# Gated recurrence of a decoder layer: levels 0 to 5 in a compact tile of 32x32 diagonal blocks, keys grown on GpSimd, and a pair's tail spread over the next pair's levels

## What was changed

Levels 0 to 5 only need the diagonal 32x32 blocks of the score matrix. The new kernel multiplies just these: sixteen 32x32 products a chunk and level (four heads, four blocks) instead of four of 128x128, each written to the partitions of its block, so that the bank holds a tile of 128x(4x32), and VectorE multiplies, then copies by mask, 128 columns instead of 512 into a compact tile `C`. Level 6 multiplies the two 32x32 blocks beside the diagonal, level 7 the one 64x64 block; neither is masked, and ScalarE copies them, and the blocks of `C`, into `A`, whose rest is zeroed once. GpSimd grows the keys of levels 1 to 7 while VectorE grows the queries. The tail of a pair is cut into pieces that each engine runs between the levels of the next pair (of the last chunk for the last pair). `Q` and `K` have four buffers for that. The loops are unrolled. For the last chunk, the nine masked copies of its keys (`KZ`) have three buffers in turn, and six of the copies come between the advances of the states.

```diff
+        def grow_keys(c, l):
+            p, b = c // 2, c % 2
+            half = 1 << (l - 1)
+            m = HGH * (128 >> l)
+            pool.wait_ge(lv_full[b], 8 * p + l + 1)
+            pool.wait_ge(q_grown[b], 8 * p + l)
+            if l >= 2:
+                pool.wait_ge(k_grown[b], 7 * p + l - 1)
+            tt = TL[l - 1][:, b].rearrange("p (m two) -> p m two", two=2)
+            kk = K[:, c % 4].rearrange("p (m two x) -> p m two x", two=2, x=half)
+            pool.tensor_tensor(kk[:, :, 0], kk[:, :, 0], tt[:, :, 1:2].to_broadcast([128, m, half]), ALU.mult).then_inc(k_grown[b], 1)
...
+        for p in range(PAIRS):
+            for l in range(1, LV + 1):
+                for b in range(2):
+                    grow_keys(2 * p + b, l)
...
+        def near(c, n=128):
+
             for h in range(HGH):
-                ins = pe.matmul(PS[0:n, b, 128 * h:128 * h + n], K[:, b, 128 * h:128 * h + n], Q[:, b, 128 * h:128 * h + n],
-                                start=True, stop=True)
...
+                for g, m in groups(n):
+                    at = 128 * h + g
+                    ins = pe.matmul(PS[g:g + m, c % 2, 32 * h:32 * h + m], K[:, c % 4, at:at + m], Q[:, c % 4, at:at + m], start=True, stop=True)
+            ins.then_inc(lv_full[c % 2], 1)
...
+        def level(c, l):
+            p, b, s = c // 2, c % 2, c % 4
+            if l == 0:
+                pe.wait_ge(in_ready, c + 1)
+                if p:
+                    pe.wait_ge(seven_out, 2 * (p - 1) + b + 1)
+            else:
+                pe.wait_ge(q_grown[b], 8 * p + l)
+                if l > 1:
+                    pe.wait_ge(k_grown[b], 7 * p + l - 1)
+                if l < 6:
+                    pe.wait_ge(taken[b], 6 * p + l)
+            if l < 6:
+                near(c)
+            elif l == 6:
+                if p:
+                    pe.wait_ge(six_out, 2 * p)
+                for h in range(HGH):
+                    for g in (0, 64):
+                        at = 128 * h + g
+                        ins = pe.matmul(PS[g:g + 32, 7, 128 * b + 32 * h:128 * b + 32 * (h + 1)], K[:, s, at:at + 32], Q[:, s, at + 32:at + 64],
+                                        start=True, stop=True, skip_group_check=True)
+                ins.then_inc(lv_full[b], 1)
+            else:
+                pe.wait_ge(taken[b], 6 * p + 6)
+                for h in range(HGH):
+                    at = 128 * h
+                    ins = pe.matmul(PS[0:64, b, 64 * h:64 * (h + 1)], K[:, s, at:at + 64], Q[:, s, at + 64:at + 128], start=True, stop=True)
+                ins.then_inc(lv_full[b], 1)
...
+        def tail(c, l):
+
+            if l == 0:
+                turn_k(c)
+                turn_k(c + 1)
+            if l == 1:
+                outputs(c)
+            if l == 3:
+                outputs(c + 1)
+            if l == 4:
+                turn_out(c)
+
+        for p in range(PAIRS):
             for l in range(LV + 1):
                 for b in range(2):
...
+                    level(2 * p + b, l)
+                if p:
+                    tail(2 * (p - 1), l)
+                    if l == 6:
+                        turn_out(2 * p - 1)
...
+        for p in range(PAIRS):
+            c = 2 * p
+            if p:
+                keep_k(c - 2)
+                keep_k(c - 1)
+                for x in (c - 2, c - 1):
+                    squares(x)
+                    root(x)
+            bring(c + 2, 128 if c + 2 < FULL else LAST)
+            if c + 3 < FULL:
+                bring(c + 3)
+            if p:
+                keep_out(c - 2)
+            if p == 0:
+                act.wait_ge(zeroed, 4)
             for b in range(2):
...
+                act.wait_ge(taken[b], 6 * p + 6)
+                if p:
+                    act.wait_ge(o_full, c - 1 + b)
+                for g, m in groups(128):
+                    act.copy(A[g:g + m, b, :, g:g + m], c3(C[g:g + m, b]))
             for b in range(2):
...
+                act.wait_ge(lv_full[b], 8 * p + 7)
             for b in range(2):
...
+                for g in (0, 64):
+                    ins = act.copy(A[g:g + 32, b, :, g + 32:g + 64], c3(PS[g:g + 32, 7, 128 * b:128 * (b + 1)]))
+                ins.then_inc(six_out, 1)
+            if p:
+                keep_out(c - 1)
             for b in range(2):
...
+                act.wait_ge(lv_full[b], 8 * p + 8)
+                act.copy(A[0:64, b, :, 64:128], PS[0:64, b, 0:256].rearrange("p (h t) -> p h t", h=HGH)).then_inc(seven_out, 1)
...
-                r = only or n
-                dve.copy_predicated(a[0:r, :, 0:r], masks[0:r, l - 1, :, 0:r], p[0:r, :, 0:r]).then_inc(lv_used[b], 1)
+                r, w = only or n, only or 32
+                dve.copy_predicated(a[0:r, :, 0:w], masks[0:r, l - 1, :, 0:w], p[0:r, :, 0:w]).then_inc(taken[b], 1)
...
+            dve.wait_ge(q_grown[b], 8 * p + l)
+            half, m = 1 << (l - 1), HGH * (128 >> l)
+            tt = TL[l - 1][:, b].rearrange("p (m two) -> p m two", two=2)
+            qq = Q[:, c % 4].rearrange("p (m two x) -> p m two x", two=2, x=half)
+            dve.tensor_tensor(TL[l][:, b] if l < LV else total[:, c % 4], tt[:, :, 0], tt[:, :, 1], ALU.mult)
+            dve.tensor_tensor(qq[:, :, 1], qq[:, :, 1], tt[:, :, 0:1].to_broadcast([128, m, half]), ALU.mult).then_inc(q_grown[b], 1)
...
+        def tail(c, l):
+
+            if l == 1:
+                advance(c)
+            if l == 2:
+                mean(c)
+            if l == 3:
+                finish(c)
+                advance(c + 1)
+            if l == 4:
+                mean(c + 1)
...
+        for p in range(PAIRS):
             for l in range(LV + 1):
                 for b in range(2):
...
+                    if l < 6:
+                        if l == 0 and p:
+                            dve.wait_ge(seven_out, 2 * (p - 1) + b + 1)
+                        take_level(b, l, 8 * p + l + 1)
+                    else:
+                        dve.wait_ge(lv_full[b], 8 * p + l + 1)
+                    grow(2 * p + b, l)
+                if p:
+                    tail(2 * p - 2, l)
+                    if l == 5:
+                        finish(2 * p - 1)
...
+        def keys(b):
+            if b >= 3:
+                dve.wait_ge(u_full, FULL + b - 2)
+            dve.tensor_scalar(KZ[0:n, b % 3], KR[0:n, 0], bmask[0:n, b:b + 1], None, ALU.mult).then_inc(kz_ready, 1)
+
+        for b in range(3):
+            keys(b)
...
```

More of the change, by code:

```diff
@@ L1095, in stage_recurrence @@
     mark = arena.at
-    LV = 7
+    LV, LC = 7, 5
     FULL = NT - 1
+    PAIRS = FULL // 2
     NB = 1 + SAMPLES
-    Q, K, A = arena.take(2, HGH * 128), arena.take(2, HGH * 128), arena.take(2, HGH * 128)
-    TL = [arena.take(2, HGH * (128 >> l)) for l in range(LV + 1)]
+    Q, K = arena.take(4, HGH * 128), arena.take(4, HGH * 128)
+    TL = [arena.take(2, HGH * (128 >> l)) for l in range(LV)]
+    total = arena.take(4, HGH)
+    C = arena.take(2, HGH * 32)
+    A = arena.take(2, HGH, 128)
+    AL = arena.take(HGH, LAST)
     KR = arena.take(2, HGH * 128)
@@ L1105, in stage_recurrence @@
     carrier = arena.take(18)
-    mask_words = arena.take(LV * HGH * 128 // 4).bitcast(I32)
-    masks = mask_words.bitcast(mybir.dt.uint8).rearrange("p (l h t) -> p l h t", l=LV, h=HGH)
+    mask_words = arena.take(LC * HGH * 32 // 4).bitcast(I32)
+    masks = mask_words.bitcast(mybir.dt.uint8).rearrange("p (l h t) -> p l h t", l=LC, h=HGH)
     samp = arena.take(SAMPLES, HGH, HGD)
     QZ = arena.take(HGH, NB, LAST)
-    KZ = arena.take(NB, HGH * 128)
+    KZ = arena.take(3, HGH * 128)
     bmask = arena.take(NB)
-    eye = arena.take(HGH, 128)
-    consts, samp_in, state_zero, qz_zero, qz_ready = sem("r_consts"), sem("r_samp"), sem("r_s0"), sem("r_qz0"), sem("r_qz")
-    in_ready = [sem("r_in0"), sem("r_in1")]
+    eye = arena.take(HGH, 32)
+    consts, samp_in, zeroed, qz_ready = sem("r_consts"), sem("r_samp"), sem("r_s0"), sem("r_qz")
+    in_ready = sem("r_in")
     lv_full = [sem("r_lf0"), sem("r_lf1")]
-    lv_used = [sem("r_lu0"), sem("r_lu1")]
-    grown = [sem("r_g0"), sem("r_g1")]
+    taken = [sem("r_lu0"), sem("r_lu1")]
+    q_grown = [sem("r_g0"), sem("r_g1")]
+    k_grown = [sem("r_k0"), sem("r_k1")]
+    six_out, seven_out, a_ready = sem("r_six"), sem("r_sev"), sem("r_a")
     partial = sem("r_part")
@@ L1124, in h3, with c3, groups @@
         return v.rearrange("p (h t) -> p h t", h=HGH)[:, :, 0:n]
+    def c3(v):
+        return v.rearrange("p (h t) -> p h t", h=HGH)
+    def groups(n):
+        return [(32 * g, min(32, n - 32 * g)) for g in range(-(-n // 32))]
     block = S.block()
@@ L1140, in _ @@
     def _(pool):
[L1141 to L1145, removed]
+        pool.memset(state.rearrange("p h v -> p (h v)"), 0.0).then_inc(zeroed, 1)
+        pool.memset(A.rearrange("p b h t -> p (b h t)"), 0.0).then_inc(zeroed, 1)
+        pool.memset(AL.rearrange("p h t -> p (h t)"), 0.0).then_inc(zeroed, 1)
```

(197 more changed lines are left out.)

53 lines of the change are left out of this document (13 added, 40 removed).

## The computation

```python
def hgrn_chunk(S0, q, k, v, log_f):
    '''S_t = diag(f_t) S_{t-1} + k_t v_t^T (k_t = 1 - f_t, v_t = i_t),  o_t = S_t^T q_t.'''
    cum = jnp.cumsum(log_f, axis=2)
    decay = exp(where(causal, cum[t] - cum[s], -inf))
    attn = jnp.einsum('bhtd,bhsd,bhtsd->bhts', q, k, decay)
    o = attn @ v + (q * exp(cum)) @ S0
    S = exp(cum[last]) * S0 + (k * exp(cum[last] - cum)).T @ v
# then, per head:  rms_norm(o, hg_norm) * silu(hg_gate)
```

## Baseline

| | |
|---|---|
| median of three runs | 2763.63 us (2760.39 to 2768.46) |
| the profiled execution | 2758.39 us, its span 2756.5 us |
| TensorE matmul busy over the span | 2468.7 us (90%) |
| VectorE busy | 1338.6 us (49%) |
| ScalarE busy | 1043.2 us (38%) |
| GpSimd busy | 621.3 us (23%) |
| granted TensorE clock, mean | 0.954 of full speed |

### Its profile

One profiled execution on the slowest core, in us unless ns is written; L12 is line 12 of the kernel. 1 busy time (PEld: TensorE's weight loads), 2 busy tenths in 40 slices (PEclk: granted clock), 3 DMA queues, 4 the chain that ended last, 5 costly groups with the idle time before them and its releaser, 6 DMA issues. The chain is left out here.

```text
span 2756.5 us, 36943 instructions
## 1 busy us (share of the span) xinstructions
PE 2468.7 (90%) x13254; PEld 1847.7 (67%) x13254; DVE 1338.6 (49%) x2670; ACT 1043.2 (38%) x1662; POOL 621.3 (23%) x516
## 2 busy tenths in 40 slices
PE   7899799899867599999997869999999999999990
PEld 4456566564456466666453449999998999989990
DVE  0544355001267301011365147777777777777764
ACT  1156443000122100000121036666666666766652
POOL 0022421000000000000045014434443433444433
PEclk9999899999999799999998989999999999999995
DMA  3000142200100220010112179999999999999964
GB/s 133 0 12 1 70 164 77 103 23 0 41 1 0 80 93 34 34 46 0 59 34 103 42 264 278 284 289 285 282 291 278 283 294 278 292 285 286 283 175 157
DMA packets 113754, 395.26 MB, mean 143 GB/s; under 512 B 41590, under 2 KB 50886, under 8 KB 85254
## 3 DMA queue, kind: packets, MB, share of 16 engines
q1 hardware_dynamic: 78390, 269.63, 27.7%
q0 software_dynamic: 35296, 124.70, 18.3%
HBM read 325.74 MB, written 69.13 MB: 143 GB/s over the span
## 5 line engine op out<-in xcount | busy, mean ns | idle before, releaser
L1963 PE MATMUL banks<-split 128*128 128x384 f32 x1792 | 538.5, 363 | 0.0
L2077 DVE TENSOR_TENSOR split<-rest,split 128x2048 fp32r<-128x2048 f32 x192 | 438.7, 2285 | 107.8 <-ACT split L2021 107.8
L1961 PE MATMUL banks<-split 128*128 128x192 f32 x2048 | 482.8, 256 | 0.0
L1983 PE MATMUL banks<-split 128*128 128x512 f32 x1536 | 406.5, 407 | 13.8 <-ACT rest L2034 11.4
L1961 PEld LDWEIGHTS banks<-split 128*128 128x128 f32 x2048 | 389.2, 192 | 2.7
L2021 ACT CAST split<-rest 128x2048 fp32r<-128x2048 f32 x192 | 359.3, 1904 | 64.0 <-DMA rest<-in_w_exp_gate 59.3
L1422 PE MATMUL banks<-big 128*128 128x368 f32 x1152 | 359.1, 475 | 14.3 <-DMA big<-in_w_merge 14.3
L1911 POOL DMA_INDIRECT y_rows<-rest x128 | 264.6, 2067 | 331.5 <-ACT rest L2034 293.2
L1963 PEld LDWEIGHTS banks<-split 128*128 128x128 f32 x1792 | 339.1, 189 | 0.0
L1422 PEld LDWEIGHTS banks<-big 128*128 128x128 f32 x1152 | 220.2, 191 | 152.9 <-issue 16.8
L1983 PEld LDWEIGHTS banks<-split 128*128 128x128 f32 x1536 | 276.3, 190 | 68.8 <-ACT rest L2034 15.1
(11 more groups left out here) (331 smaller groups left out, 3099.1 us busy)
## 6 DMA issues: line engine op xcount, KB each, us to landing
rest<-in_w_exp_gate SPq DMA_DIRECT2D x64, 1024.0 KB, 8.9
rest<-in_w_exp_up SPq DMA_DIRECT2D x64, 1024.0 KB, 7.0
rest<-in_w_exp_down SPq DMA_DIRECT2D x64, 1024.0 KB, 6.8
big<-in_w_merge SPq DMA_DIRECT2D x8, 1536.0 KB, 6.2
big<-in_w_cols SPq DMA_DIRECT2D x11, 512.0 KB, 3.7
x_rows<-big SPq DMA_DIRECT2D x9, 512.0 KB
y_rows<-big SPq DMA_DIRECT2D x9, 512.0 KB, 2.6
big<-in_x_cols SPq DMA_DIRECT2D x3, 1472.0 KB, 17.6
```

What stands on the lines that cost most here:

```text
L1961: ins = pe.matmul(PS[:, banks[f], 0:CAP], wr[:, s, j, LO, at:at + 128], x[:, k, 0:2], start=False, stop=False)
L1963: ins = pe.matmul(PS[:, banks[f], 0:2 * CAP], wr[:, s, j, HI, at:at + 128], x[:, k], start=False, stop=(k == KD - 1))
L1983: ins = pe.matmul(PS[:, DBANK[c]], hr[:, a, f, HALF * hf:HALF * hf + 128], wr[:, s, DOWN, b, at:at + 512], start=(f == 0 and j == 0), stop ...
L2077: dve.tensor_tensor(wr[:, s, j, LO], raw[:, s, j], wr[:, s, j, HI].bitcast(F32), ALU.subtract).then_inc(parted[j], 1)
```

## Measured

The edit saved 2.3% of the run time.

| | before | after |
|---|---|---|
| median of four runs | 2765.36 us (2760.39 to 2768.46) | 2701.34 us (2695.99 to 2707.75) |
| ratio, 95% interval | | 0.9773 [0.9751, 0.9794]: 63 us faster |
| first pair's start to the last chunk's start | 747.94 to 908.48: 160.5 us | 745.41 to 837.79: 92.4 us |
| last chunk's start to the next stage's first product | 908.48 to 962.6: 54.1 us | 837.79 to 894.2: 56.4 us |

The gain lies where the change acts: in the trace the four pairs take 68 us less, the last chunk 2 us more. With one profiled execution of each, no run here tells whether that is more than the spread of the executions, whose times before lie 8 us apart.

What follows compares the result with a forecast made beforehand. TensorE was to pace the levels after the change: four pairs in about 129 instead of 163 us, 34 saved, less 7 for the last chunk, net 27 us, giving 2736 us, range 2708 to 2764.

Steps and rivals of the forecast that it cites:

- VectorE paces the levels, and the tail is mostly waiting: Four pairs before: VectorE runs gapless through the levels, mostly waits 17.6 us through tail and turn; period 40.8 us, four 163.
- TensorE then becomes the pace: Levels after the change: 32 records of 32 columns at 50 ns, 1.6 us a chunk, 3.2 to 3.6 us a level.
- The rival: Small products on TensorE: 0.11 us each, 3.5 us a chunk, kernel near 2812 us; chance of slower 0.12.
- The sum: Four pairs: about 129 instead of 163 us, 34 saved, less 7 taken back, net 27 us.
- the 7 us taken back for the last chunk: Last chunk: it now holds the last pair's tail, and `KZ` copies come between the states; 7 us off the saving.
- the first term: A pair without a tail: six levels 21 us, levels 6 and 7 about 5, seam 2 to 3; 28 us.
- Half of each copy, and the keys, leave VectorE: VectorE's levels: more than half of each 726 ns masked copy and the 420 ns key products go, keys to GpSimd.
- The prediction's 1.7 us for VectorE's part of a level: VectorE's cost for a level of two chunks after the change: about 1.7 us instead of 2.8.

## Afterwards

### Why the prediction was right in direction and wrong in size

The kernel went from 2765.4 to 2701.3 us, where 2736 was forecast, with a range from 2708 to 2764. A pair is two chunks of 128 tokens that go through eight levels in turn; its tail is the work behind the levels (outputs, advance of the state, norm, transposes).

**The main cause of the gain** is that VectorE no longer waits through each pair's tail and the turn to the next pair. Before, it was busy 27.8 of the 40.8 us of a pair and idle for 13. With the tail's pieces between the next pair's levels, and nothing else of the arithmetic changed (full-width products and copies, keys on VectorE; the extra buffers, early loads, unrolled loops and the last chunk's new key buffers are in), a pair took 28.6 us with 27.3 us of VectorE, and the kernel ran at 0.9832 of before: 46 of the 63 us. Moving only the tail back behind its pair, in the changed kernel, cost 26 us. How much of the 46 us the unrolled loops and early loads would give alone was not tried, but the trace of that last run gives an estimate: with the tail behind its pair VectorE waited 1.28 us for the next pair's first product, where it had waited 6.70 before, and 1.25 where it had waited 4.03 for the last chunk's. By three turns and that one, up to 19 us of the 46 are owed to them and not to the spread tail. They are in both runs, so the parts do not add up to 63: without the spread tail the rest of the change still gained 37 us.

**"VectorE paces the levels, and the tail is mostly waiting":** right. The trace had both numbers, 23.2 us of levels (with one gap of 0.42) and 17.6 of tail and turn; only the fourth period is shorter, so that four took 160.5 us and not 163.

**"TensorE then becomes the pace":** this step failed. It put a record of the small products (one matmul line of the trace; an f32 product shows as two) at 50 ns, a chunk's 32 at 1.6 us, and a level of two chunks at 3.2 to 3.6 us. A record took 14 ns at full clock, a chunk 0.46 us (0.65 at a granted clock of 0.50, the lower level of 1.2 GHz), and VectorE paced the levels of the first pair, busy 15.9 of 16.3 us. The 32 small records stream as many columns as eight of full width, 1024, and took 0.46 us against 1.13; with 64 columns each in place of 32 they took 0.65 us at full clock. The products of the four blocks go to four separate groups of 32 output partitions, and these times fit products that overlap; no run put them all into one group. The Trainium skill says it in "TensorEngine Tiling (Array Packing)", section "Key Properties": different tiles can load weights and multiply in parallel. By that rule the estimate was too high, and the trace agrees: 0.46 us for the 32 records. The rival, that a small product costs as much as a large one, was further off (its four periods of 55 us, moreover, make some 2820 us and not 2812). Whether TensorE would have paced the levels at 1.6 us a chunk, no run shows: with 64 columns a product, 0.65 us a chunk at full and 1.07 at half clock, the kernel was 1 us slower.

**The sum.** A pair without a tail was forecast at 28 us and took 16.3. The tail between the levels was forecast to add 5 to 6 us, as work of TensorE, and added 9.5 (25.8 less 16.3): 3.8 of VectorE's own work and 5.7 of its waits. The four pairs were forecast at 129 us and took 92.4, which is 37 us of the miss; the 7 us taken back for the last chunk were 2.3. So the first term alone is larger than the miss: it was four times 12 us too high, and the tail, sized too small, gave back some 12.

**"Half of each copy, and the keys, leave VectorE":** the copies did (726 to 295 ns), yet putting the full tile back cost only 7 us and putting the keys back 3 us by the ratios, and both intervals overlap that of the change. The prediction's 1.7 us for VectorE's part of a level, which its sum did not use, is more than its terms leave (2.8 less two key products of 0.34 to 0.42 and half of two copies of 0.73 is 1.2 to 1.4); the levels took 2.0 us on average (16.3 us for eight), nearer to 1.7 by luck, as VectorE's products grew. Three things took what the copies and keys gave.

First, GpSimd's key products hold VectorE up. The timeline of the first pair after, both engines:

```profile
747.13 1.82 POOL L1169 TENSOR_TENSOR big<-big 128x256 f32<-128x256 f32 x2 [1.85 <-PE banks L1188]
...
747.28 0.97 DVE L1424 TENSOR_TENSOR big<-big 128x256 f32<-128x256 f32 x1
748.17 1.05 DVE L1425 TENSOR_TENSOR big<-big 128x256 f32<-128x256 f32 x1
749.16 0.30 DVE L1413 COPY_PREDICATED big<-big,banks 128x128 f32<-128x128 uint8 x1
...
749.69 0.41 DVE L1425 TENSOR_TENSOR big<-big 128x256 f32<-128x256 f32 x1
```

The same product takes 0.41 us alone and 1.05 us beside a GpSimd product, and ends 0.27 us behind it (749.22 against 748.95), as if it had waited for that one's end. With the keys back on VectorE they took 0.42 us on average, where it was 0.53. The Trainium skill states the mechanism in "SBUF — State Buffer", section "SBUF: two separate sides": a VectorE operation with two SBUF inputs and a GpSimd operation that reads SBUF take the shared port pair in turn, each for its whole length. The trace agrees. A masked copy, which reads a bank, keeps its 0.30 us.

Second, where pairs meet, the chain runs through ScalarE, and VectorE waits. The second pair's end in the changed kernel's timeline:

```profile
782.54 1.08 PE L1257 MATMUL banks<-base,big 128*128 128x128 f32 x4 [1.71 <-ACT big L1347]
783.56 1.97 PE L1218 MATMUL banks<-big 128*64 128x64 f32 x16
784.71 0.16 DVE L1424 TENSOR_TENSOR big<-big 128x4 f32<-128x4 f32 x1 [2.30 <-PE banks L1218]
...
786.84 0.75 PE L1188 MATMUL banks<-big 128*32 128x32 f32 x64 [1.31 <-ACT big L1382]
```

The transpose of the last output (L1257) stands on TensorE ahead of level 7 (L1218) and waits for a copy by ScalarE; VectorE stands for 2.30 us; and the next pair's first products wait another 1.31 us for ScalarE's copy of level 7 (L1382). With the full tile there are no such copies, and no wait of over 0.22 us where the pairs meet.

Third, the granted clock. In the three pairs with a tail it was 0.87, 0.80 and 0.80, with TensorE busy 17.9 of 25.8 us in the second; with the full tile it was 1.00, with TensorE busy 23.8 of 26.6. TensorE's products for the two advances of the state in the second pair, and VectorE's second advance:

```profile
766.47 1.06 PE L1249 MATMUL banks<-big 128*128 128x128 f32 x8
...
773.90 1.81 PE L1249 MATMUL banks<-big 128*128 128x128 f32 x8
...
775.82 1.12 DVE L1449 SCALAR_TENSOR_TENSOR big<-big,banks 128x128 f32<-128x128 f32 x4 [1.48 <-PE banks L1249]
```

With the chunk's output products, which stand ahead of them, the first ones took 2.87 us at a granted clock of 1.00 (2.4 GHz), and VectorE waited 0.18; the second ones took 4.50 us at 0.62, partly at the lower level of 1.2 GHz, and it waited 1.48. The other two pairs with a tail show the same: 1.13 and 1.57 us of wait at 0.77 and 0.68, none at 1.00.

With the full tile a pair with a tail is only 0.8 us longer than with the compact one. That these waits are what keeps the compact tile's saving is read from the traces; no run took them away.

### What to carry to other kernels

Where the pacing engine idles through a serial tail, count that idle time first: here filling it with the next round's work, with the unrolled loops and early loads that this takes, was worth 46 us, and trimming the engine's own instructions by three tenths (27.8 to 19.7 us a pair) only 17 more. Before calling another engine the new pace, size its new instructions with care: here 32 small records into four groups of output partitions took 0.46 us, where 1.6 had been assumed. Work moved from VectorE to GpSimd can come back as longer operations: here VectorE's busy time in a pair was 20.25 us with the key products and 19.73 without them; its masked copies, which read a bank, were not lengthened. And look at the granted clock after trimming TensorE's work: here it fell to 0.80 to 0.87 where it was 1.00 with the full tile.

### What the runs showed of the hardware

- 32 records of 128x32 weights and 32 columns, in four groups of output partitions, took TensorE 0.46 us at full clock and 0.65 at half clock; with 64 columns 0.65 and 1.07.
- An f32 product of two SBUF tiles, 128x256, took VectorE 0.41 us, and up to 1.06 us beside a GpSimd product of the same size.
- With the small products issued three times, TensorE ran 128 records in 1.93 us and then stood 1.2 to 1.4 us with no data to wait for; the instruction queue moved one packet more for each 132 records more. The changed kernel's 60 packets are 15 more than before, and no such regular pauses stand in its timeline.
- In the first pair after, the granted clock was 0.50, with TensorE busy 10.7 of 16.3 us in short bursts; with full-width products, keys on VectorE and the tail between levels it was 1.00, with TensorE busy 23.9 of 28.6 us.
- The same output and state products of a chunk (eight of 128x128 with A and the state, four for the advance) took 2.87 us at a granted clock of 1.00, and 3.69 to 4.50 us where it was 0.77 to 0.62.
